# Gate pairs of a Strassen-type projection: 512-column products into seven rotating banks, copied to SBUF before they are combined

## The chip, the cores and the metric

The kernel runs on one core of a Trainium2 chip. The metric is the device time of one execution in microseconds (us); lower is better. Engines: PE (TensorE, the matmuls), DVE (VectorE), ACT (ScalarE), POOL (GpSimd) and SP (SyncE, which issues most loads).

## The reference

One decoder layer on 512 tokens of width 2048. The input projection `u @ w_in` gives, among much else, two gates of 2048 columns each:

```python
u = rmsnorm(h, g_mix[layer])
proj = u @ w_in[layer]
...
m = jax.nn.sigmoid(gate_a) * (y_a @ p_a[layer]) + jax.nn.sigmoid(gate_b) * (y_b @ p_b[layer])
h = h + m @ w_o[layer]
...
h = h + (jax.nn.silu(gate) * val) @ w_down[layer]
```

The change is in how 24 of the 32 tiles (128 columns each) of gate_a and gate_b are computed, and nowhere else.

## The kernel before, in words

Every float32 operand is split into a rounded high part and a low remainder, and a product is three matmuls: high by high, high weight by low input, low weight by high input. ACT makes the high parts, DVE subtracts to make the low ones. Four stages follow each other: the eight heads with their projections; the gates; the two branches and the output projection (lines 2049 to 2051); the feed-forward part (the largest).

**The gate pairs.** Eight gate tiles are computed plainly. The other 24 go in 12 pairs (`GATE_PAIRS`), a pair being one column tile of gate_a and one of gate_b. A pair is a 2 by 2 block product in the Strassen-Winograd form: seven products of 128x128 weight blocks (A12, A22, ... and the sums S1 to S4) with 256-token halves (B11, B21, B22 and the differences T1 to T4), instead of eight. The contraction of 2048 is walked in 8 slots of 256 (`KP`), so the stage has 96 slots (`PAIR_SLOTS`). One slot is, for seven products, three matmuls of 256 columns (`gate_slot`, lines 2289 to 2291): 21 matmuls. A pair accumulates in four PSUM banks, two products to a bank, and the next pair takes the other four (`gate_bank`).

**Weights of a slot.** SP loads a slot's blocks into one of three raw places (`g_raw`) once the low weights three slots earlier exist. Even slots arrive with their sums S1 to S4 done (448 KB, line 538); odd slots arrive with four blocks (256 KB, line 540), and DVE makes the sums in three instructions (`gate_sums`, lines 1611, 1616, 1618). Then ACT writes the high parts (`gate_hi`, line 915, which also waits until PE has finished the slot three back), and DVE the low parts (`gate_lo`, line 1622). PE waits for the low parts (`w_ready`) at the start of every slot.

**Order of the work.** Each engine runs its own program in order; a loop over the 96 slots in the ACT and the DVE program writes that order down. In slot j both handle the weights of slot j + 2, and DVE the sums of slot j + 3. A finished pair is combined during the next pair's first five slots: ACT copies one half bank (`gate_p1`, line 921), DVE runs three 256-column instructions (lines 1631, 1634, 1636), two of 512 that write the two outputs (1641, 1647) and two of 512 that scale them by the token factors (1650). POOL stores the two results (line 664).

**A wide form exists further on.** In the feed-forward part, columns from number 7 on (`WIDE`) use seven banks, one to a product. A bank's two halves hold two partial sums: one 512-column matmul takes a high weight block against [high input | low input] side by side (`wide_high`, line 2336), and one 256-column matmul adds the low weight times the high input to the first half (`wide_low`, line 2342). The halves are then added by ACT and DVE (lines 1043, 1038, 1831).

Of the kernel before, what the change touches and what calls it, by code (L numbers as in the profile page):

```python
# [22 lines left out]
F32R = mybir.dt.float32r  # L23
# [138 lines left out]
def build_program(nc, x_t, wstream, wgates, wslots, wfirst, params, out_t):  # L162
# [20 lines left out]
    R4 = R3 + KT * T  # L183
    u_hi = sb("u_hi", KT * SEQ, R1, F32R)
    u_lo = sb("u_lo", KT * SEQ, R1 + KT * T, F32R)
    m_hi = sb("m_hi", KT * SEQ, R1, F32R)
# [42 lines left out]
    t_at = [R3 + j * 4 * T for j in range(4)] + [32 * 1024, 40 * 1024, tile[0], tile[4]]  # L229
    t_hi = [sb(f"t_hi{j}", 2 * SEQ, a, F32R) for j, a in enumerate(t_at)]  # L230
    u_raw = [sb(f"u_raw{j}", 2 * SEQ, a) for j, a in enumerate(t_at)]
    t_lo = [sb(f"t_lo{j}", 2 * SEQ, a + 2 * T, F32R) for j, a in enumerate(t_at)]
    g_out = [sb(f"g_out{j}", SEQ, tile[10 + j]) for j in range(2)]
# [220 lines left out]

    def gate_bank(k):

        return 4 * ((k + 1) % 2)

# [27 lines left out]
    with nc.Block() as block:  # L486
# [221 lines left out]
        def _(act):  # L708
# [208 lines left out]
            def gate_p1(k):  # L917
                act.wait_ge(unit_done, gate_unit(k))
                if k > 0:
                    act.wait_ge(tile_out, 2 + TILES_G + GATE_TILES + 2 * k)  # L920
                act.activation(gg_sum[:, 0:HALF], bank[gate_bank(k)][:, 0:HALF], ACT.Copy).then_inc(p1_ready, 1)

# [110 lines left out]
            def low_halves(f, late):  # L1033

                if late:
                    act.wait_ge(slot_done, START_F[f] + KP)
                    act.wait_ge(s_raw_ready, f)
                    act.activation(part_list(late_sum, 4), bank_halves(EARLY, 7, 1),
                                   ACT.Copy).then_inc(low_copied, 1)
                else:  # L1040
                    act.wait_ge(early_done, f - WIDE + 1)
# [123 lines left out]
        def _(dve):  # L1165
# [459 lines left out]
            def gate_pair(k, q):  # L1625

                b0, done = gate_bank(k), 5 * k
                stores = 16 * ((GATE_TILES + 2 * k) // 2)
                if q == 0:
                    dve.wait_ge(p1_ready, k + 1)  # L1630
                    dve.tensor_tensor(gu_sum[:, :], bank[b0][:, HALF:SEQ], gg_sum[:, 0:HALF],
                                      ALU.subtract).then_inc(gate_step, 1)
                    dve.wait_ge(gate_step, done + 1)
                    dve.tensor_tensor(gv_sum[:, :], gu_sum[:, :], bank[b0 + 3][:, 0:HALF],
                                      ALU.subtract).then_inc(gate_step, 1)
                    dve.scalar_tensor_tensor(out=gg_sum[:, HALF:SEQ], in0=bank[b0 + 2][:, HALF:SEQ], scalar=-1.0,
                                             in1=gu_sum[:, :], op0=ALU.mult, op1=ALU.subtract).then_inc(gate_step, 1)
                if q == 1:
                    dve.wait_ge(gate_stored[1], stores)
                    dve.wait_ge(gate_step, done + 2)  # L1640
                    dve.tensor_tensor(g_out[1][:, :].rearrange("p (a c) -> p a c", a=2),
                                      gv_sum[:, :].unsqueeze(1).broadcast_to((P, 2, HALF)),
                                      bank[b0 + 2][:, :].rearrange("p (a c) -> p a c", a=2), ALU.add).then_inc(gate_step, 1)
                if q == 2:
                    dve.wait_ge(gate_stored[0], stores)
                    dve.wait_ge(gate_step, done + 3)
                    dve.tensor_tensor(g_out[0][:, :], bank[b0 + 1][:, :], gg_sum[:, :], ALU.add).then_inc(gate_step, 1)
                if q > 2:
                    dve.wait_ge(gate_step, done + (5, 4)[q - 3])
                    dve.tensor_tensor(g_out[q - 3][:, :], g_out[q - 3][:, :], r_tok[:, :],  # L1650
                                      ALU.mult).then_inc(tile_out, 1)

# [207 lines left out]
            def combine(n, f):  # L1860
# [6 lines left out]
                b0 = 4 * (f == 1)  # L1867
                dve.wait_ge(p1_ready, GATE_PAIRS + fn + 1)
                dve.tensor_tensor(u_sum[:, :], bank[b0][:, HALF:SEQ], g_sum[:, 0:HALF],
# [172 lines left out]
        def _(pe):  # L2042
# [225 lines left out]
            def gate_slot(j):  # L2268
                k, kp = divmod(j, KP)
                n = START_P + j  # L2270
                b0 = gate_bank(k)
                if kp == 0:
                    if k == 0:
                        pe.wait_ge(ms_ready, 3 * HEADS)
                    else:
                        pe.wait_ge(tile_out, 2 + TILES_G + GATE_TILES + 2 * (k - 1))
                if k == 0:
                    pe.wait_ge(t_kp_ready, kp + 1)
                pe.wait_ge(w_ready, n + 1)
                even, odd = 2 * kp * SEQ, (2 * kp + 1) * SEQ  # L2280
                for w, x, b, half in PRODUCTS:
                    out = bank[b0 + b][:, half * HALF:(half + 1) * HALF]
                    wh, wl = (blocks(t[j % PLACES], w) for t in (g_hi, g_lo))
# [8 lines left out]
                ins.then_inc(unit_done, 1)  # L2292

            for j in range(PAIR_SLOTS):
                gate_slot(j)
            pe.wait_ge(tile_out, 2 + TILES2 - 2)
# [251 lines left out]
```

## Time and profile before

| | |
|---|---|
| runs shown | 2771.50, 2772.21, 2772.53 us; median 2772.21 |
| profiled execution | 2771.78 us, with a span of 2770.3 us |
| PE busy | 2765.0 us (100%) |
| DVE busy | 2112.8 us (76%) |
| ACT busy | 1279.6 us (46%) |
| POOL busy | 428.1 us (15%) |
| granted TensorE clock | 1.00 |

The span runs from the first to the last instruction; the profiled execution's own time is 1.48 us more. Busy shares are means over stages. Matmuls are pipelined: the time from one start to the next, not the duration of one, is what a matmul costs a full PE.

### The profile page before, as it was taken

How to read it: one execution, taken by the hardware profiler on the slowest of the kernel's cores; microseconds unless marked ns; L12 is line 12 of the kernel's file. 1: busy time of each engine (PE TensorE's matmuls, PEld its weight loads, DVE VectorE, ACT ScalarE, POOL GpSimd, SP SyncE). 2: the span in 40 equal slices, each digit the busy share in tenths (PEclk: the TensorE clock that was granted, in tenths of full speed). 3: DMA queues.
4: the chain of work that ended last, by engine and by line, in shares of the span. 5: the costliest groups of instructions: out<-in, count | busy, mean ns of one | idle time of the engine just before them, and what ended most of it. 6: DMA issues, size and time to landing. Idle time of an engine off the chain costs nothing.

```text
span 2770.3 us, 41204 instructions
## 1 busy us (share of the span) xinstructions
PE 2765.0 (100%) x14822; PEld 2401.9 (87%) x14822; DVE 2112.8 (76%) x3539; ACT 1279.6 (46%) x1735; POOL 428.1 (15%) x579
## 2 busy tenths in 40 slices
PE   9999999999999999999999999999999999999999
PEld 7888888888889999888889988888888888888888
DVE  7776777677777877444468988888888888888884
ACT  5444443444333334333345555555555554555554
POOL 1022154324400000000100111111101111110112
PEclk9999999999999999999999999999999999999999
DMA  5464585666535555444455665666656666666667
GB/s 177 149 179 107 168 201 126 186 185 128 112 119 159 169 171 181 138 142 144 144 167 142 148 141 140 137 137 145 136 139 137 142 140 135 143 136 139 138 144 164
DMA packets 187447, 410.98 MB, mean 148 GB/s; under 512 B 22288, under 2 KB 50320, under 8 KB 186128
## 3 DMA queue, kind: packets, MB, share of 16 engines
q1 hardware_dynamic: 120240, 283.90, 33.5%
q0 software_dynamic: 67040, 124.82, 24.6%
q8 instruction: 110, 1.80, 0.3%
q14 instruction: 57, 0.47, 0.1%
HBM read 347.81 MB, written 112.72 MB: 166 GB/s over the span
## 4 chain that ended last, share of the span: by engine, by line
PE 98%; DVE 1%; DMA 0%; SPq 0%; ACT 0%; issue 0%; DVEq 0%
PE bank L2336 17%; PE bank L2049 12%; PE bank L2051 12%; PE bank L2050 12%; PE bank L2342 9%; PE bank L2433 6%; PE bank L2432 6%; PE bank L2436 6%; PE bank L2289 3%; PE bank L2290 3%; PE bank L2291 3%; PE bank L2397 2%; PE bank L2399 2%; PE bank L2398 2%; PE bank L2123 1%; DMA w_raw<-wstream 0%
## 5 line engine op out<-in xcount | busy, mean ns | idle before, releaser
L1002 ACT ACTIVATE w_hi<-w_two 128x896 fp32r<-128x896 f32 (+1 forms) x528 | 433.1, 838 | 448.7 <-DVE w_two L1794 406.4
L1801 DVE TENSOR_TENSOR w_lo<-w_two,w_hi 128x896 fp32r<-128x896 f32 (+1 forms) x528 | 496.9, 953 | 87.5 <-ACT w_hi L1002 87.4
L2336 PE MATMUL bank<-v_parts,w_hi 128*128 128x512 f32 x2072 | 503.8, 391 | 0.0
L2336 PEld LDWEIGHTS bank<-v_parts,w_hi 128*128 128x128 f32 x2072 | 379.6, 188 | 72.7
L2049 PE MATMUL bank<-u_hi,w_hi 128*128 128x512 f32 x1000 | 393.9, 394 | 0.2 <-DVE w_lo L1170 0.2
L2051 PE MATMUL bank<-u_hi,w_lo 128*128 128x512 f32 x1000 | 389.6, 390 | 0.0
L2050 PE MATMUL bank<-u_lo,w_hi 128*128 128x512 f32 x1000 | 389.4, 389 | 0.0
L696 POOL DMA_DIRECT2D out_t<-stage x168 | 142.6, 850 | 1158.5 <-ACT stage L1074 1122.6
L1170 DVE TENSOR_TENSOR w_lo<-w_raw,w_hi 128x1024 fp32r<-128x1024 f32 x189 | 230.4, 1222 | 111.9 <-ACT w_hi L714 109.8
L2342 PEld LDWEIGHTS bank<-v_parts,w_lo 128*128 128x128 f32 x2072 | 268.1, 191 | 11.5
L2342 PE MATMUL bank<-v_parts,w_lo 128*128 128x256 f32 x2072 | 271.7, 283 | 0.0
L2433 PE MATMUL bank<-s_lo,w_hi 128*128 128x512 f32 x698 | 271.6, 389 | 0.0
L2432 PE MATMUL bank<-s_hi,w_hi 128*128 128x512 f32 x698 | 271.6, 389 | 0.0
L2051 PEld LDWEIGHTS bank<-u_hi,w_lo 128*128 128x128 f32 x1000 | 187.7, 188 | 40.0
L2049 PEld LDWEIGHTS bank<-u_hi,w_hi 128*128 128x128 f32 x1000 | 187.8, 188 | 39.3 <-DVE w_lo L1170 1.1
L2050 PEld LDWEIGHTS bank<-u_lo,w_hi 128*128 128x128 f32 x1000 | 187.9, 188 | 38.0 <-issue 0.2
L714 ACT ACTIVATE w_hi<-w_raw 128x1024 fp32r<-128x1024 f32 x189 | 197.4, 1049 | 41.5 <-DMA w_raw<-wstream 41.4
L2436 PE MATMUL bank<-s_hi,w_lo 128*128 128x512 f32 x698 | 189.1, 389 | 0.0
L915 ACT ACTIVATE g_hi<-g_raw 128x896 fp32r<-128x896 f32 x96 | 91.1, 951 | 137.8 <-DVE g_raw L1618 100.1
L2436 PEld LDWEIGHTS bank<-s_hi,w_lo 128*128 128x128 f32 x698 | 131.0, 188 | 27.2
L2432 PEld LDWEIGHTS bank<-s_hi,w_hi 128*128 128x128 f32 x698 | 131.1, 188 | 27.0
L2433 PEld LDWEIGHTS bank<-s_lo,w_hi 128*128 128x128 f32 x698 | 131.1, 188 | 27.0
(310 smaller groups left out, 5244.2 us busy)
## 6 DMA issues: line engine op xcount, KB each, us to landing
w_two<-wslots SPq DMA_DIRECT2D x504, 256.0 KB, 2.7
w_raw<-wstream SPq DMA_DIRECT2D x189, 512.0 KB, 3.5
out_t<-stage POOLq DMA_DIRECT2D x168, 256.0 KB, 4.7
sums_scratch<-wfirst POOLq DMA_DIRECT2D x72, 448.0 KB, 5.8
g_raw<-sums_scratch SPq DMA_DIRECT2D x48, 448.0 KB, 3.3
g_raw<-wgates SPq DMA_DIRECT2D x48, 256.0 KB, 3.0
w_two<-sums_scratch SPq DMA_DIRECT2D x24, 448.0 KB, 3.2
sums_scratch<-sums_scratch POOLq DMA_DIRECT2D x72, 128.0 KB, 4.4
```

The costliest lines, as they stand in the source:

```text
L714: act.activation(w_hi[slot][:, :], w_raw[slot][:, :], ACT.Copy).then_inc(w_hi_ready, 1)
L1002: act.activation(w4_hi[ring][:, 0:width], w4_raw[ring][:, 0:width], ACT.Copy).then_inc(w4_hi_ready, 1)
L1170: dve.tensor_tensor(w_lo[slot][:, :], w_raw[slot][:, :], w_hi[slot][:, :].bitcast(F32), ALU.subtract).then_inc(w_ready, 1)
L1801: dve.tensor_tensor(w4_lo[ring][:, 0:width], w4_raw[ring][:, 0:width], w4_hi[ring][:, 0:width].bitcast(F32), ALU.subtract).then_inc(w4_rea ...
L2049: nc.tensor.matmul(out, wh, hi, start=first, stop=False)
L2050: nc.tensor.matmul(out, wh, lo, start=False, stop=False)
L2051: return nc.tensor.matmul(out, wl, hi, start=False, stop=last)
L2336: return nc.tensor.matmul(bank[j].rearrange("p (a c) -> p a c", a=2), w4_hi[ring][:, w * P:(w + 1) * P], both, start=kp == 0, stop=kp == K ...
L2342: return nc.tensor.matmul(bank[j][:, 0:HALF], w4_lo[ring][:, w * P:(w + 1) * P], part(v_hi[kp], x), start=False, stop=False, skip_group_ch ...
L2432: nc.tensor.matmul(out, wh, s_hi[f % 8][:, :], start=first and f == fs[0], stop=False)
L2433: nc.tensor.matmul(out, wh, s_lo[f % 8][:, :], start=False, stop=False)
L2436: ins = nc.tensor.matmul(out, w4_lo[ring][:, k * P:(k + 1) * P], s_hi[f % 8][:, :], start=False, stop=last and f == fs[-1])
```

## The change

Eleven of the twelve pairs (`WIDE_PAIRS`) take the wide form; the twelfth keeps 21 matmuls a slot. A wide slot is seven 512-column and seven 256-column matmuls. The seven banks rotate by one from pair to pair (`gate_banks`), so a new pair's first product has a free bank and each further one needs the bank that the old pair's preceding product has left. ACT copies each of the seven banks whole to SBUF (`gate_copy`, 512 columns each) as its last matmul ends, and PE's first slot of the next pair waits for these copies one by one. DVE then adds the two halves of each product in SBUF (`wide_early` for three products, `wide_late` for four) and combines as before. To let PE see high and low input as one operand, `u_hi` and `u_lo` (and `t_hi`, `t_lo`) become views of one tensor; `g_parts` lies in quarters of it that the pairs do not read. In each pair's first and seventh slot DVE's block sums stand ahead of the low weights instead of behind them.

```diff
+WIDE_PAIRS = GATE_PAIRS - 1
+SPLIT = 4
+GATE_STEPS = 7
...
-    def gate_bank(k):
-
-        return 4 * ((k + 1) % 2)
+    def gate_banks(k):
+
+        return [(2 - k + j) % 8 for j in range(7)]
+
+    def gate_copies(k):
+
+        return 7 * min(k, WIDE_PAIRS) + max(k - WIDE_PAIRS, 0)
...
+            def gate_copy(k):
+                act.wait_ge(gate_step, GATE_STEPS * k)
+                for c, b in enumerate(gate_banks(k)):
+                    if c < 6:
+                        act.wait_ge(early_done, 6 * k + c + 1)
+                    else:
+                        act.wait_ge(unit_done, gate_unit(k))
+                    act.activation(g_parts.rearrange("p (a x) -> p a x", a=2)[:, :, 2 * c * SEQ + HALF:2 * c * SEQ + SEQ],
+                                   bank[b].rearrange("p (a c) -> p a c", a=2), ACT.Copy).then_inc(p1_ready, 1)
...
             for j in range(PAIR_SLOTS):
-                if j > 0 and j % KP == 0:
-                    gate_p1(j // KP - 1)
                 if j == 0:
                     gate_hi(1)
                 if j + 2 < PAIR_SLOTS:
                     gate_hi(j + 2)
...
+                if j % KP == KP - 1 and j // KP < WIDE_PAIRS:
+                    gate_copy(j // KP)
...
+            def wide_early(k):
+
+                dve.wait_ge(p1_ready, gate_copies(k) + EARLY)
+                dve.tensor_tensor(gate_high(0, EARLY), gate_high(0, EARLY), gate_low(0, EARLY),
+                                  ALU.add).then_inc(gate_step, 1)
+
+            def wide_late(k):
+
+                dve.wait_ge(p1_ready, gate_copies(k) + 7)
+                dve.tensor_tensor(gate_high(EARLY, 7 - EARLY), gate_high(EARLY, 7 - EARLY), gate_low(EARLY, 7 - EARLY),
+                                  ALU.add).then_inc(gate_step, 1)
...
             for j in range(PAIR_SLOTS):
                 if j == 0:
                     gate_lo(1)
+                k, q = j // KP - 1, j % KP
+                first = (k >= 0 and q == 0) or (q == KP - 2 and j // KP < WIDE_PAIRS)
+                if k >= 0 and q == 0:
+                    wide_early(k)
+                if first:
+                    gate_sums(j + 3)
+                if k >= 0 and q == 0:
+                    wide_late(k)
                 if j + 2 < PAIR_SLOTS:
                     gate_lo(j + 2)
                 else:
                     split_lo(START_P + j + 2, (j + 2) % WSLOTS)
-                if j + 3 < PAIR_SLOTS and j % 2 == 0:
+                if k >= 0 and q == 0:
+                    wide_step(k)
+                if j + 3 < PAIR_SLOTS and j % 2 == 0 and not first:
                     gate_sums(j + 3)
-                if j >= KP and j % KP < 5:
-                    gate_pair(j // KP - 1, j % KP)
+                if k >= 0 and 0 < q < 4:
+                    wide_pair(k, q)
...
+                if kp == 0:
+                    gate_highs(j, 0, SPLIT)
+                    pe.wait_ge(w_ready, n + 1)
+                    gate_lows(j, 0, SPLIT)
+                    gate_highs(j, SPLIT, 7)
+                    ins = gate_lows(j, SPLIT, 7)
+                elif kp == KP - 1:
+                    pe.wait_ge(w_ready, n + 1)
+                    gate_lows(j, 0, EARLY)
+                    gate_highs(j, 0, EARLY)
+                    gate_lows(j, EARLY, 7)
+                    ins = gate_highs(j, EARLY, 7)
```

`gate_highs` are the 512-column matmuls, `gate_lows` the 256-column ones. In the slots between, even ones run their seven highs first and odd ones their seven lows first, and only the lows wait for `w_ready`. `wide_step` and `wide_pair` are the combination: one 256-column instruction in the next pair's first slot, two of 256 and one of 512 in its second, two of 512 in its third, one of 512 in its fourth.

DVE, from the seventh slot of the first pair to the first slot of the second. `g_raw` rows are block sums, `g_lo` rows low weights. Before:

```order
L1622 TENSOR_TENSOR g_lo_69<-g_raw_63,g_hi_66 128x896 [waits w_hi_ready]
L1611 TENSOR_TENSOR g_raw_61<-g_raw_61 128x256 [waits g_raw_in0]
L1616 TENSOR_TENSOR g_raw_61<-g_raw_61 128x128 [waits gw_step]
L1618 TENSOR_TENSOR g_raw_61<-g_raw_61 128x128 [waits gw_step]
L1622 TENSOR_TENSOR g_lo_67<-g_raw_61,g_hi_64 128x896 [waits w_hi_ready]
L1622 TENSOR_TENSOR g_lo_68<-g_raw_62,g_hi_65 128x896 [waits w_hi_ready]
L1611 TENSOR_TENSOR g_raw_63<-g_raw_63 128x256 [waits g_raw_in2]
L1616 TENSOR_TENSOR g_raw_63<-g_raw_63 128x128 [waits gw_step]
L1618 TENSOR_TENSOR g_raw_63<-g_raw_63 128x128 [waits gw_step]
L1631 TENSOR_TENSOR gu_sum<-bank,gg_sum 128x256 [waits p1_ready]
L1634 TENSOR_TENSOR gv_sum<-gu_sum,bank 128x256 [waits gate_step]
L1636 SCALAR_TENSOR_TENSOR gg_sum<-bank,gu_sum 128x256
```

Now:

```order
L1637 TENSOR_TENSOR g_raw_61<-g_raw_61 128x256 [waits g_raw_in0]
L1642 TENSOR_TENSOR g_raw_61<-g_raw_61 128x128 [waits gw_step]
L1644 TENSOR_TENSOR g_raw_61<-g_raw_61 128x128 [waits gw_step]
L1648 TENSOR_TENSOR g_lo_69<-g_raw_63,g_hi_66 128x896 [waits w_hi_ready]
L1648 TENSOR_TENSOR g_lo_67<-g_raw_61,g_hi_64 128x896 [waits w_hi_ready]
L1682 TENSOR_TENSOR g_parts<-g_parts 128x3x256 [waits p1_ready]
L1637 TENSOR_TENSOR g_raw_63<-g_raw_63 128x256 [waits g_raw_in2]
L1642 TENSOR_TENSOR g_raw_63<-g_raw_63 128x128 [waits gw_step]
L1644 TENSOR_TENSOR g_raw_63<-g_raw_63 128x128 [waits gw_step]
L1688 TENSOR_TENSOR g_parts<-g_parts 128x4x256 [waits p1_ready]
L1648 TENSOR_TENSOR g_lo_68<-g_raw_62,g_hi_65 128x896 [waits w_hi_ready]
L1694 TENSOR_TENSOR g_parts<-g_parts 128x256 [waits gate_step]
```

The sums of the second pair's second slot (`g_raw_61`) moved ahead of the low weights `g_lo_69`; the low weights `g_lo_68` now stand behind two waits for ACT's copies and one for a load.

ACT, at the same place. `g_hi` rows are high weights, `bank` rows copies out of PSUM. Before:

```order
L915 ACTIVATE g_hi_64<-g_raw_61 128x896 [waits unit_done,gw_sums]
L921 ACTIVATE gg_sum<-bank 128x256 [waits unit_done]
L915 ACTIVATE g_hi_65<-g_raw_62 128x896 [waits unit_done,g_raw_in1]
L915 ACTIVATE g_hi_66<-g_raw_63 128x896 [waits unit_done,gw_sums]
L915 ACTIVATE g_hi_64<-g_raw_61 128x896 [waits unit_done,g_raw_in0]
```

Now:

```order
L933 ACTIVATE g_hi_64<-g_raw_61 128x896 [waits unit_done,gw_sums]
L946 ACTIVATE g_parts<-bank 128x2x256 [waits early_done,gate_step]
L946 ACTIVATE g_parts<-bank 128x2x256 [waits early_done] x5
L946 ACTIVATE g_parts<-bank 128x2x256 [waits unit_done]
L933 ACTIVATE g_hi_65<-g_raw_62 128x896 [waits unit_done,g_raw_in1]
```

Seven copies of 512 columns stand where one of 256 stood, behind the high weights of the next pair's second slot and ahead of those of its third.

## Rows read from the trace of the kernel before

**Rows 1.** The page: span, busy time of each engine, and the chain that ended last.

```profile
span 2770.3 us, 41204 instructions
PE 2765.0 (100%) x14822; PEld 2401.9 (87%) x14822; DVE 2112.8 (76%) x3539; ACT 1279.6 (46%) x1735; POOL 428.1 (15%) x579
PE 98%; DVE 1%; DMA 0%; SPq 0%; ACT 0%; issue 0%; DVEq 0%
```

**Rows 2.** Busy time by stretch, the gate pairs: PE, PEld, DVE, ACT, POOL, clock, DMA, GB/s.

```profile
835.00:1076.00 241.00, 241.00 (x2011) 241.00 (x2010) 190.58 (x322) 100.46 (x111) 13.45 (x25) 1.00 0.54 167
```

**Rows 3.** Timeline of PE (start, us): first matmul of two slots, first after the stage.

```profile
834.74 0.28 PE L2289 MATMUL bank<-u_hi,g_hi 128*128 128x256 f32 x1
...
837.25 0.33 PE L2289 MATMUL bank<-u_hi,g_hi 128*128 128x256 f32 x1
...
1077.10 0.47 PE L2049 MATMUL bank<-y_hi,w_hi 128*128 128x512 f32 x1 [0.25 <-issue]
```

**Rows 4.** Chain that ended last (start, us): one wide feed-forward column, eight slots.

```profile
1660.88 1.59 PE bank L2336 x7
1662.46 1.67 PE bank L2342 x14
1664.14 3.20 PE bank L2336 x14
...
1678.76 1.61 PE bank L2336 x7
1680.37 0.23 PE bank L2432
```

**Rows 5.** Timeline of DVE in the gate pairs.

```profile
859.60 1.08 DVE L1622 TENSOR_TENSOR g_lo<-g_raw,g_hi 128x896 fp32r<-128x896 f32 x1
860.60 0.68 DVE L1641 TENSOR_TENSOR g_out<-gv_sum,bank 128x512 f32<-128x512 f32 x1
861.21 1.09 DVE L1622 TENSOR_TENSOR g_lo<-g_raw,g_hi 128x896 fp32r<-128x896 f32 x1
862.22 0.42 DVE L1611 TENSOR_TENSOR g_raw<-g_raw 128x256 f32<-128x256 f32 x1
862.67 0.29 DVE L1616 TENSOR_TENSOR g_raw<-g_raw 128x128 f32<-128x128 f32 x1
863.00 0.29 DVE L1618 TENSOR_TENSOR g_raw<-g_raw 128x128 f32<-128x128 f32 x1
863.21 0.68 DVE L1647 TENSOR_TENSOR g_out<-bank,gg_sum 128x512 f32<-128x512 f32 x1
```

**Rows 6.** Timeline of DVE in the wide feed-forward part.

```profile
1680.34 0.96 DVE L1831 TENSOR_TENSOR early_sum<-bank,early_sum 128x768 f32<-128x768 f32 x1 [2.37 <-ACT early_sum L1043]
1681.21 0.68 DVE L1801 TENSOR_TENSOR w_lo<-w_two,w_hi 128x512 fp32r<-128x512 f32 x1
1681.81 1.22 DVE L1831 TENSOR_TENSOR late_sum<-bank,late_sum 128x1024 f32<-128x1024 f32 x1
1682.94 0.41 DVE L1838 TENSOR_TENSOR early_sum<-early_sum 128x256 f32<-128x256 f32 x1
1683.39 0.43 DVE L1841 TENSOR_TENSOR early_sum<-early_sum 128x256 f32<-128x256 f32 x1
1683.74 0.42 DVE L1844 SCALAR_TENSOR_TENSOR early_sum<-late_sum,early_sum 128x256 f32<-128x256 f32 x1
```

**Rows 7.** Timeline of ACT: high weights and follower; one bank copy; two in a row.

```profile
1060.10 0.95 ACT L915 ACTIVATE g_hi<-g_raw 128x896 fp32r<-128x896 f32 x1 [2.15 <-DVE g_raw L1618]
1060.96 1.90 ACT L935 ACTIVATE y_hi<-y_raw 128x2048 fp32r<-128x2048 f32 x1
...
2733.02 0.58 ACT L1074 ACTIVATE stage_end<-bank 128x512 f32<-128x512 f32 x1
...
2737.58 1.09 ACT L1074 ACTIVATE stage_end<-bank 128x512 f32<-128x512 f32 x2 [0.70 <-PE bank L2436]
```

**Rows 8.** Waits in the gate pairs: total us, times, longest us.

```profile
DVE g_raw L1611 <- DMA g_raw<-wgates: 0.6, 1, 0.6
...
SPq L540 <- DVE g_lo L1622: 70.6, 46, 2.3
```

**Rows 9.** One load of an odd slot each: four views by tile, by issue time.

```profile
L540 SPq DMA_DIRECT2D g_raw<-wgates x1: 327/327/327, 867.4 to 867.4; - x1
DMA to landing us min/median/max: 4.5/4.5/4.5
...
L540 SPq DMA_DIRECT2D g_raw<-wgates x1: 328/328/328, 1048.8 to 1048.8; - x1
DMA to landing us min/median/max: 3.2/3.2/3.2
...
L540 SPq DMA_DIRECT2D g_raw<-wgates x1: 328/328/328, 897.8 to 897.8; - x1
DMA to landing us min/median/max: 2.5/2.5/2.5
...
L540 SPq DMA_DIRECT2D g_raw<-wgates x1: 328/328/328, 1038.9 to 1038.9; - x1
DMA to landing us min/median/max: 3.1/3.1/3.1
```

More of the change, by code:

```diff
@@ L918, in gate_p1 @@
                 act.wait_ge(unit_done, gate_unit(k))
[L919 to L921 removed]
+                act.activation(gg_sum[:, 0:HALF], bank[gate_banks(k)[0]][:, 0:HALF], ACT.Copy).then_inc(p1_ready, 1)
+            def gate_copy(k):
[7 more added lines that the diff above has]
+                                   bank[b].rearrange("p (a c) -> p a c", a=2), ACT.Copy).then_inc(p1_ready, 1)
             def high_sums(kp):
@@ L1642, in gate_pair @@
                                       gv_sum[:, :].unsqueeze(1).broadcast_to((P, 2, HALF)),
-                                      bank[b0 + 2][:, :].rearrange("p (a c) -> p a c", a=2), ALU.add).then_inc(gate_step, 1)
+                                      bank[b[2]][:, :].rearrange("p (a c) -> p a c", a=2), ALU.add).then_inc(gate_step, 1)
                 if q == 2:
@@ L1646, in gate_pair @@
                     dve.wait_ge(gate_step, done + 3)
-                    dve.tensor_tensor(g_out[0][:, :], bank[b0 + 1][:, :], gg_sum[:, :], ALU.add).then_inc(gate_step, 1)
+                    dve.tensor_tensor(g_out[0][:, :], bank[b[1]][:, :], gg_sum[:, :], ALU.add).then_inc(gate_step, 1)
                 if q > 2:
@@ L2270, in gate_slot @@
                 n = START_P + j
[L2271 to L2278, printed above, removed]
+                b = gate_banks(k)
                 pe.wait_ge(w_ready, n + 1)
                 even, odd = 2 * kp * SEQ, (2 * kp + 1) * SEQ
-                for w, x, b, half in PRODUCTS:
-                    out = bank[b0 + b][:, half * HALF:(half + 1) * HALF]
+                for w, x, i, half in PRODUCTS:
+                    if kp == 0 and half == 0:
+                        pe.wait_ge(p1_ready, gate_copies(k - 1) + i)
+                    out = bank[b[i]][:, half * HALF:(half + 1) * HALF]
                     wh, wl = (blocks(t[j % PLACES], w) for t in (g_hi, g_lo))
@@ L2292, in gate_slot, with gate_moving, gate_highs @@
                 ins.then_inc(unit_done, 1)
+            def gate_moving(kp, x):
+                if x >= T1:
+                    t, at_ = t_both[kp], (x - T1) * HALF
+                else:
+                    t, at_ = u_both, {B21: (2 * kp + 1) * SEQ, B22: (2 * kp + 1) * SEQ + HALF, B11: 2 * kp * SEQ}[x]
+                return t.rearrange("p (a c) -> p a c", a=2)[:, :, at_:at_ + HALF]
+            def gate_highs(j, i0, i1):
+                k, kp = divmod(j, KP)
+                for i in range(i0, i1):
+                    w, x = WIDE_PRODUCTS[i]
+                    if kp == 0 and k == 0 and i == 6:
+                        pe.wait_ge(tile_out, 2 + TILES_G + GATE_TILES - 1)
+                    if kp == 0 and k == 1 and i == 0:
+                        pe.wait_ge(tile_out, 2 + TILES_G + GATE_TILES)
+                    if kp == 0 and k > 0:
+                        pe.wait_ge(p1_ready, gate_copies(k - 1) + i)
+                    ins = nc.tensor.matmul(bank[gate_banks(k)[i]].rearrange("p (a c) -> p a c", a=2),
+                                           blocks(g_hi[j % PLACES], w), gate_moving(kp, x), start=kp == 0,
+                                           stop=kp == KP - 1, skip_group_check=True)
+                    if kp == KP - 1 and i < 6:
+                        ins.then_inc(early_done, 1)
+                return ins
@@ new lines, in gate_lows, with gate_wide @@
+            def gate_lows(j, i0, i1):
+                k, kp = divmod(j, KP)
+                for i in range(i0, i1):
+                    w, x = WIDE_PRODUCTS[i]
+                    ins = nc.tensor.matmul(bank[gate_banks(k)[i]][:, 0:HALF], blocks(g_lo[j % PLACES], w),
+                                           gate_moving(kp, x)[:, 0, :], start=False, stop=False, skip_group_check=True)
+                return ins
+            def gate_wide(j):
+                k, kp = divmod(j, KP)
+                n = START_P + j
+                if j == 0:
+                    pe.wait_ge(ms_ready, 3 * HEADS)
+                if k == 0:
+                    pe.wait_ge(t_kp_ready, kp + 1)
+                pe.wait_ge(w_hi_ready, n + 1)
+                if kp == 0:
[10 more added lines that the diff above has]
+                    ins = gate_highs(j, EARLY, 7)
+                elif kp % 2 == 0:
+                    gate_highs(j, 0, 7)
+                    pe.wait_ge(w_ready, n + 1)
+                    ins = gate_lows(j, 0, 7)
+                else:
+                    pe.wait_ge(w_ready, n + 1)
+                    gate_lows(j, 0, 7)
+                    ins = gate_highs(j, 0, 7)
+                return ins
```

58 lines of the change are left out of this document (46 added, 12 removed).

## The prediction

> **What bounds the kernel now.** I read the page first: PE is busy for the whole span and the chain that ended last is 98% PE [rows 1]. So an edit pays only if PE needs less time, and costs as soon as PE has to wait. Next I read the busy time of the gate pairs: PE 241.00 of 241.00 us at full granted clock, DVE 190.58, ACT 100.46, POOL 13.45 [rows 2]; DVE is 79% full and the only engine near a limit. The timeline of PE gives the price of a slot: from 834.74 to the end of the pairs at 1076.85 (1077.10 less the 0.25 that the next stage waits) are 242.11 us for 96 slots, 2.522 us each, 20.18 a pair [rows 3]. The chain through one wide feed-forward column gives the new form: eight slots from 1660.88 to 1680.37, 19.49 us, 2.436 a slot [rows 4]. Reader, see in these two views that both forms run gapless, so their difference is a price and not a wait. Last come the waits, for what is late by little.
>
> **The PE part.** 21 matmuls of 256 columns become seven of 512 and seven of 256. Measured: 2.522 - 2.436 = 0.086 us a slot, times 88 wide slots = **7.6 us saved**, 0.27% of the time, if PE never waits. The wide form wins because a 512-column matmul costs 1.59/7 = 0.227 us where two of 256 cost 2 x 0.120 [rows 3, 4]. The split slots (four and three products) change width more often than [rows 4]; 1.61 against 1.59 for seven highs says 0.02 a change at most, here 0. The Trainium skill, TensorE: Matmul & The Clock Gate, section Back-to-back issue gap, gives a warm matmul N/2.4 + 2.5 ns, by which two of 256 cost only 2.5 ns more than one of 512 and my estimate of the whole saving would be 88 x 7 x 2.5 ns = 1.5 us. The rows show 0.086/7 = 12 ns a product instead, and they decide.
>
> **What is added, and beside what.** Per wide pair ACT makes seven bank copies instead of one of half a bank: 0.51 from start to start (two end after 1.09, one lasts 0.58 [rows 7]). DVE adds halves, 768 columns in 0.87 and 1024 in 1.13 from start to start [rows 6]; its other combining instructions keep their widths. DVE goes from 0.79 x 20.18 = 16.0 to 18.0 us a pair, 92% of 19.49. That fits in the sum, so the question is order: DVE works its list in the written order, and `wide_late` stands in it waiting for ACT's last copy, ahead of low weights that PE and SP need.
>
> **One turn of that queue.** Let G be the start, on ACT, of the high weights of a pair's second slot (issued in the seventh copy's slot, ahead of the copies).
> 1. ACT: 0.86 until the first copy, 6 x 0.51 to the seventh, 0.58 to its end: G + 4.50 [rows 7]; `wide_late` can start at G + 4.54.
> 2. DVE meanwhile: the low weights of the first slot end at G + 1.0. SP waits for them to load the fourth slot (that is what SP waits for today too, 70.6 us in 46 waits [rows 8]). It lands L1 later, and its block sums, 0.99 [rows 5], now stand ahead of `wide_late`: G + 1.0 + L1 + 0.99.
> 3. From `wide_late` to the end of the seventh slot's low weights DVE has, from start to start: `wide_late` 1.13; low weights of five slots, four at 1.00 and the last to its end at 1.08; one set of sums 0.99; the combination, 0.34 three times, 0.61, 0.72 (the next one waits for its result), 0.61, 0.61, together 3.57 [rows 5, 6]: **10.77 us**.
> 4. SP then issues the load of the next pair's second slot (0.03); it lands L2 later; the three sums end after 1.07 [rows 5], ACT starts 0.04 later: that is the next G.
>
> So a pair cannot be shorter than (later of steps 1 and 2) + 10.77 + 0.03 + L2 + 1.11, and not shorter than PE's 19.49. In the kernel before, DVE waited for a load of this kind once in the stage, 0.6 us [rows 8]; here **landing times set the pace**.
>
> The trace has both landings, but not in this order of work, so I bound them. L1: the load follows the large one of the slot before by about 2.1 us and no store is near; ten odd loads of the trace stand like this (first 877.66, last 1059.10) and take 2.5 to 3.1 [rows 9], median 2.6; I take that, by which step 2 ends at G + 4.6, just behind step 1. L2: DVE scales the two results just before, so POOL's two stores and the large load of the first slot are under way; ten odd loads beside stores (first 867.37, last 1048.81) take 3.1 to 4.5, mean 3.35 [rows 9]; I take the mean, since a late landing is paid in full. Bounds for L2: 2.5 and 4.5.
>
> Then a pair takes 4.6 + 10.77 + 0.03 + 3.35 + 1.11 = **19.86 us**, 0.32 less than 20.18 instead of 0.69 less. PE spends the other 0.37 waiting at the bank hand-over: its sixth copy ends at G + 0.86 + 2.55 + 0.58 = G + 3.99, and PE wants that bank 2.436 + 6 x 0.227 + 4 x 0.120 = 4.28 us after the last slot's start.
>
> **Sum.** First pair 0.69; ten pairs at 0.32: 3.2; together 3.9. Three ends I bound from zero to 0.6 each and take at 0.3: the first hand-over (the first pair still carries T sums on DVE), the third slot of the narrow last pair (its low weights stand behind `wide_late`: G + 4.6 + 1.13 + 1.08 = G + 6.8, wanted at 2.436 + 2 x 2.522 = 7.48 from a start that lies up to 0.6 before G), and the start of the next stage, whose first low weights are already 0.25 late [rows 3]. The earlier block sums, the views over one tensor and the extra semaphore counts cost nothing: they add no instruction and PE covers them (order alone, no work). SP's loads and POOL's stores keep number and order. Gain: 3.9 - 0.9 = **3.0 us**. The profiled execution (2771.78) would take 2768.8; the median shown is 0.43 above it, so I forecast **2769.2**.
>
> About 0.2% (5.5 us) is what a measurement of this kernel can tell from no change. The ceiling of 7.6 is little over it, so most cases end within it.
>
> **Rivals.**
> - *The loads land as quiet ones do, PE sets the pace.* With L2 = 2.9 or less a pair takes PE's 19.49 and some 0.1 at the hand-over, 19.59, and ten times 0.59 and 0.69, less 0.6 for the ends: 6.0, median 2766.2. For it: most quiet odd loads are that quick [rows 9]. Against it: the stores are not moved away. The Trainium skill, DMA: Bandwidth & Descriptors, section Anatomy of one DMA — SWDGE (gpsimd) path, fits 2.0 us + bytes/436e3 to DMAs issued by POOL, an estimate of 2.6 for these 256 KB, by which this rival would hold. The trace's loads beside stores are all slower. Chance 0.20.
> - *Slower: the block sums moved ahead wait for a late load with DVE's whole queue behind them.* Today such a landing hides. The point from which it decides is L2 = 3.67, where the pair is 20.18 again. The stores now lie 1.6 us apart with both loads among them, closer than before. At 4.5, seen once in ten [rows 9], a pair takes 21.0: ten times 0.83 more, less 0.69, and 0.9: 8.5 slower, 2780.7. At 4.2 it is 5.5 slower. Chance 0.12.
> - *The copies come slower than 0.51 apart*, as each writes two pieces 32 KB apart, which no row shows; the bound above is their full 0.58. Then `wide_late` starts at G + 4.96 and a pair takes 20.22: nothing is gained but the first pair's 0.69, and 0.4 and the ends are lost, 2772.8. Chance 0.10.
> - *The change doesn't do what it says on PE*: a 512-column matmul costs two of 256, 0.240. Then a slot stays at 2.52, a pair at 20.18, and only the ends are left: 2772.2 to 2773.1. [Rows 4] speak against it, so 0.03. The issue-gap rule cited above would leave 1.5 us of gain here and puts the time between this case and the forecast.
> The forecast case keeps 0.55.
>
> **How the numbers follow.** Faster by over 0.2% needs the first rival nearly whole: 0.20. Slower by over 0.2% is the second: 0.12. The rest is 0.68. The range holds the forecast, the quiet case, the slow copies and L2 up to some 4.1: 2765.8 to 2776.5.
>
> **What the profile of the changed kernel would show.** Right: the wide slots run 2.436 us apart between hand-overs; PE waits some 0.3 to 0.4 us once a pair, named after ACT's copies; DVE above 88% busy in the pairs, waiting for `g_raw` loads in the seventh and first slot, where it waits for none now; pairs of 19.7 to 20.0 us. Wrong: PE waiting for low weights inside a pair; pairs at 19.5 (first rival) or above 20.2 (second); copies 0.58 apart (third); a change outside the gate pairs.

## The result, and the profile after

The changed kernel takes **2775.39 us** (median of 22 runs, 2773.71 to 2778.11), the kernel before 2772.02 (22 runs, 2771.15 to 2773.44). The ratio is **1.0012, 95% interval 1.0007 to 1.0018**: 3.4 us slower, within the 0.2% that the prediction calls no change, but on the other side of it from the 3.0 us that it forecast as gain. The profiled execution took 2773.71 us, 1.93 more than the one before.

The page of the changed kernel (span, busy time, chain that ended last):

```profile
span 2772.2 us, 40100 instructions
PE 2765.2 (100%) x14206; PEld 2368.4 (85%) x14206; DVE 2133.2 (77%) x3561; ACT 1310.1 (47%) x1801; POOL 428.0 (15%) x579
...
PE 96%; DVE 2%; DMA 1%; ACT 0%; issue 0%; SPq 0%; ACTq 0%; DVEq 0%
```

PE's share of the chain fell from 98 to 96% [rows 1]; DVE and DMA hold what it lost. The stretch of [rows 2], busy time in the same columns:

```profile
835.00:1076.00 241.00, 239.45 (x1381) 206.01 (x1380) 209.16 (x343) 129.89 (x177) 12.41 (x23) 1.00 0.53 166
```

PE is no longer busy throughout (239.45 of 241.00), DVE rose from 190.58 to 209.16 (87%), the granted clock is full. The timeline of PE, first matmul of the pairs, the end of the first pair and first matmul of the next stage:

```profile
834.31 0.39 PE L2384 MATMUL bank<-u_both,g_hi 128*128 128x512 f32 x1
...
853.47 0.86 PE L2384 MATMUL bank<-u_both,g_hi 128*128 128x512 f32 x3
...
1078.71 0.47 PE L2125 MATMUL bank<-y_hi,w_hi 128*128 128x512 f32 x1 [0.47 <-issue]
```

From the first row to the last are 244.40 us where [rows 3] show 242.36. The 2.04 us between them are the whole of the 1.93 by which the profiled executions differ. Of the three matmuls in the middle row the third, at 853.94, is the first of the second pair. The waits in the stage (total us, times, longest):

```profile
PEld bank L2384 <- ACT g_parts L946: 10.6, 31, 1.6
DVE g_raw L1637 <- DMA g_raw<-wgates: 10.4, 20, 2.0
...
PE bank L2384 <- ACT g_parts L946: 1.6, 2, 1.1
```

PE and its weight loads wait for ACT's bank copies, three times a pair, 12.2 us in all. The copies themselves are on time, seven in 3.50 us, 0.48 from start to start:

```profile
892.96 0.96 ACT L933 ACTIVATE g_hi<-g_raw 128x896 fp32r<-128x896 f32 x1 [1.39 <-DVE g_raw L1644]
893.82 3.50 ACT L946 ACTIVATE g_parts<-bank 128x512 f32<-128x512 f32 x7
```

What is late is the high weights ahead of them (the G of the prediction), which wait for DVE's block sums, which wait for a load. DVE waited for such loads 0.6 us in the stage [rows 8]; now it is 10.4 in 20. The chain that ended last, about the third pair's end (start, us, what):

```profile
887.45 4.37 DMA g_raw<-wgates
891.85 0.44 DVE g_raw L1637
...
892.93 1.01 DVE g_lo L1648
893.96 2.73 DMA g_raw<-wgates
896.71 0.44 DVE g_raw L1637
...
897.78 1.14 DVE g_parts L1688
898.92 1.00 DVE g_lo L1648
...
905.16 0.69 DVE g_out L1716
905.85 1.00 DVE g_lo L1648
906.85 0.60 DVE g_out L1716
907.45 1.01 DVE g_lo L1648
908.48 5.08 DMA g_raw<-wgates
```

This is one whole turn of DVE's queue, 887.45 to 908.48, with no PE in it. The 4.37 and 5.08 are L2, the load of the next pair's second slot; the 2.73 is L1, that of its fourth. Two of the ten L2, by tile (answers to [rows 9]):

```profile
L558 SPq DMA_DIRECT2D g_raw<-wgates x1: 328/328/328, 908.5 to 908.5; - x1
...
DMA to landing us min/median/max: 5.1/5.1/5.1
...
L558 SPq DMA_DIRECT2D g_raw<-wgates x1: 327/327/327, 950.7 to 950.7; - x1
...
DMA to landing us min/median/max: 3.4/3.4/3.4
```

In order of time the ten take 3.3, 4.4, 5.1, 3.8, 3.4, 3.9, 3.5, 3.4, 3.9 and 3.4 us, mean **3.81** where the prediction took 3.35 (the views print landings to 0.1 us; unrounded the means are 3.79 and 3.36). From the first to the last of these issues (867.47 to 1051.44) nine turns average 20.44 us; the same loads stood 20.16 apart before.

### The profile page after: what moved, and what is told of

It is laid out like the page before. It is cut to its first block, busy times and chain, and to the rows that moved or that the text cites. A ratio compares the mean times of both kernels' runs of the same rounds, so it can differ in the third digit from the quotient of the medians.

```text
span 2772.2 us, 40100 instructions
## 1 busy us (share of the span) xinstructions
PE 2765.2 (100%) x14206; PEld 2368.4 (85%) x14206; DVE 2133.2 (77%) x3561; ACT 1310.1 (47%) x1801; POOL 428.0 (15%) x579
## 4 chain that ended last, share of the span: by engine, by line
PE 96%; DVE 2%; DMA 1%; ACT 0%; issue 0%; SPq 0%; ACTq 0%; DVEq 0%
PE bank L2476 17%; PE bank L2125 12%; PE bank L2127 12%; PE bank L2126 12%; PE bank L2482 9%; PE bank L2572 6%; PE bank L2573 6%; PE bank L2576 6%; PE bank L2384 3%; PE bank L2537 2%; PE bank L2539 2%; PE bank L2538 2%; PE bank L2396 2%; PE bank L2199 1%; DVE g_lo L1648 1%; DMA g_raw<-wgates 1%
## 5 line engine op out<-in xcount | busy, mean ns | idle before, releaser
L2125 PE MATMUL bank<-u_both,w_hi 128*128 128x512 f32 x1000 | 393.9, 394 | 0.2 <-DVE w_lo L1196 0.2
L2127 PE MATMUL bank<-u_both,w_lo 128*128 128x512 f32 x1000 | 389.7, 390 | 0.0
L2126 PE MATMUL bank<-u_both,w_hi 128*128 128x512 f32 x1000 | 389.3, 389 | 0.0
L2127 PEld LDWEIGHTS bank<-u_both,w_lo 128*128 128x128 f32 x1000 | 187.7, 188 | 39.9
L2125 PEld LDWEIGHTS bank<-u_both,w_hi 128*128 128x128 f32 x1000 | 187.8, 188 | 39.0 <-DVE w_lo L1196 0.9
L2126 PEld LDWEIGHTS bank<-u_both,w_hi 128*128 128x128 f32 x1000 | 187.9, 188 | 38.2 <-issue 0.2
```

Source lines behind the costliest of these rows:

```text
L2125: nc.tensor.matmul(out, wh, hi, start=first, stop=False)
L2126: nc.tensor.matmul(out, wh, lo, start=False, stop=False)
L2127: return nc.tensor.matmul(out, wl, hi, start=False, stop=last)
```

## The experiments

| run | median, us | ratio to before, 95% interval | mean L2 | mean turn |
|---|---|---|---|---|
| before | 2771.8 to 2772.0 | | 3.35 | 20.16 |
| changed kernel | 2775.4 | 1.0012 (1.0007 to 1.0018) | 3.81 | 20.44 |
| stores later | 2769.6 | 0.9992 (0.9983 to 1.0001) | 3.13 | 19.93 |
| small load ahead | 2769.8 | 0.9993 (0.9984 to 1.0002) | 3.28 | 20.11 |
| scalings later | **2766.6** | **0.9980 (0.9971 to 0.9989)** | 3.52 | 19.69 |
| seventh slot undone | 2777.7 | 1.0022 (1.0013 to 1.0031) | 3.90 | 20.89 |
| scalings and stores later | 2767.5 | 0.9985 (0.9976 to 0.9994) | 3.45 | 19.90 |
| code moved | 2778.9 | 1.0026 (1.0016 to 1.0036) | 3.68 | 20.30 |
| stores later, small load | 2769.5 | 0.9991 (0.9981 to 1.0000) | 2.79 | 19.89 |

L2 is the mean of ten landings as the views print them, the turn that of nine, both from the one profiled execution; the experiments' medians are of 9 to 11 runs. The interval leaves out 1 for the scalings later, the seventh slot undone, the scalings and stores later and the code moved; for the other three it does not, so against the kernel before they show no clear difference. Against the changed kernel all five quicker ones are clear: their slowest run, 2771.55, lies below its quickest, 2773.71.

**Stores later.**

```diff
+                if GATE_TILES <= g < GATES - 4:
+                    pool.wait_ge(unit_done, gate_unit((g - GATE_TILES) // 2 + 1) + 1)
                 pool.dma_start(gates_dram[g // 2, g % 2, :, :], g_out[g % 2][:, :])...
```

> Edit: POOL's two stores of a wide pair wait until PE has done the first slot of the pair after the next, about 5 us after the next G, so that they lie beside neither of the two loads that DVE waits for (L1 and L2 of the prediction). All work is kept. In the profile of the changed kernel a turn is 4.68 + 10.76 + 0.03 + 3.82 + 1.11 = 20.40 us, where 3.82 is the mean of ten L2 (3.35 to 5.11). Theory A (the stores lengthen L2): L2 falls to 2.6 to 3.0; DVE has 3.07 us of other work in that time, so a turn is 19.65, 0.75 less, ten times: 2775.4 - 7.5 = 2768 (2766.5 to 2769.5), and DVE's waits for loads in the seventh slot are gone. Theory B (SP's own large load 1.6 us earlier lengthens it): L2 stays 3.5 to 4 and the time within 1.5 us of 2775.4. Theory C (the bank copies, 0.49 us apart against PE's 0.227, cost the time at the hand-over whatever DVE does): the time stays even if L2 falls.

2769.6 us, 5.8 less than the changed kernel. L2 fell to 3.13; the eight that no long instruction packet met (see code moved, below) average 2.93. One of them, by tile:

```profile
L558 SPq DMA_DIRECT2D g_raw<-wgates x1: 328/328/328, 949.7 to 949.7; - x1
...
DMA to landing us min/median/max: 2.7/2.7/2.7
```

So the stores lengthen the landing, and the landing costs time; theory C, by which the time would have stayed, falls. It came 1.6 us short of theory A's 2768: two loads still took 3.8 and 4.0, and the last pair with the start of the next stage took 22.0 us instead of 21.0, because PE waited there for low weights behind a load that landed 4.71 us after its issue at 1058.95.

**Small load ahead.**

```diff
-                    sp_.dma_start(g_raw[raw][:, :], sums_dram[j // 2, :, :])...
+                    wide = SC if j % KP == 0 and j > 0 else WC
+                    sp_.dma_start(g_raw[raw][:, 0:wide], sums_dram[j // 2, :, 0:wide])...
```

> Edit: SP's load for the first slot of each pair but the first, issued 1.6 us ahead of the load that DVE waits for, brings its four blocks alone (256 KB instead of 448); the block sums of that slot are left out and old values stand in their place, so 11 of 96 slots compute other products. Theory A (stores): L2 stays at 3.5 to 4, median within 1.5 us of 2775.4. Theory B (the large load ahead): L2 falls to 2.6 to 3.0, a turn to 19.65, median 2768 (2766.5 to 2769.5). If both loads and stores share the blame, L2 falls halfway, to 3.2 or 3.4, a turn to 19.8 to 20.0, and the median to 2770 to 2772.

2769.8 us with the stores where they were: SP's own large load 1.6 us ahead counts as much as the stores do. Theories A and B were put as alternatives, and both are right in part; the halfway case that the expectation names gave the L2 (3.28); the turn came out slightly above it (20.11), the time slightly below.

**Scalings later.** The two scalings need nothing that comes late and nobody waits for them soon, yet stood ahead of the low weights that release SP.

```diff
-                if q > 1:
-                    dve.wait_ge(gate_step, done + (7, 6)[q - 2])
-                    dve.tensor_tensor(g_out[q - 2][:, :], g_out[q - 2][:, :], r_tok[:, :],
-                                      ALU.mult).then_inc(tile_out, 1)
+                if q == 4:
+                    for i in range(2):
+                        dve.wait_ge(gate_step, done + (7, 6)[i])
+                        dve.tensor_tensor(g_out[i][:, :], g_out[i][:, :], r_tok[:, :],
+                                          ALU.mult).then_inc(tile_out, 1)
```

> Edit: the two scalings of a finished pair by the token factors (0.61 us each on DVE) move from the third and fourth slot of the next pair behind the block sums of its fifth, so behind the seventh slot's low weights, into time in which DVE waits for ACT. Step 3 is then 10.76 - 1.22 = 9.54 us, SP issues the load of the next pair's second slot 1.22 us earlier, and POOL's stores come behind that load instead of ahead of it; but the large load is then 1.0 us ahead of it instead of 1.6. My theory (one turn of DVE's queue with L2 in it sets the pair): 4.68 + 9.54 + 0.03 + L2 + 1.11 with L2 between 3.3 and 4.1 is 18.7 to 19.5, so PE's 19.49 sets the pace and some 0.1 to 0.3 is left at the hand-over: ten times 0.6 to 0.9 less than 20.39, median 2766.5 to 2769.5. If the large load ahead matters most, L2 rises to 4.1 or more and the gain is smaller, median 2770 to 2772. Theory C (the bank copies cost the time): no change, within 1.5 us of 2775.4.

**2766.6 us**, as the one-turn theory has it, and below both kernels. Its DVE about one turn:

```profile
956.92 1.22 DVE L1688 TENSOR_TENSOR g_parts<-g_parts 128x1024 f32<-128x1024 f32 x1
...
964.76 2.09 DVE L1648 TENSOR_TENSOR g_lo<-g_raw,g_hi 128x896 fp32r<-128x896 f32 x2 [0.41 <-ACT g_hi L933]
...
967.76 1.29 DVE L1717 TENSOR_TENSOR g_out<-g_out,r_tok 128x512 f32<-128x512 f32 x2
968.96 1.08 DVE L1648 TENSOR_TENSOR g_lo<-g_raw,g_hi 128x896 fp32r<-128x896 f32 x1
970.08 0.42 DVE L1637 TENSOR_TENSOR g_raw<-g_raw 128x256 f32<-128x256 f32 x1
...
975.68 1.22 DVE L1688 TENSOR_TENSOR g_parts<-g_parts 128x1024 f32<-128x1024 f32 x1
```

The five low weights that end step 3 are through at 964.76 + 2.09 = 966.85, 9.93 us after `wide_late` where it was 10.76 (0.41 of the 1.22 goes into a new wait for ACT). The scalings now fill the time in which the load is under way, and DVE waits for it 0.1 us at most at 970.08. This turn is 18.76 us (956.92 to 975.68), less than PE's 19.5: DVE can catch up after a late landing, and PE mostly sets the pace (six of its ten pairs take 19.51 to 19.54); its weight loads wait 2.0 us for the copies in the whole stage, where it was 10.6:

```profile
PEld bank L2385 <- ACT g_parts L946: 2.0, 7, 0.3
```

The edit does two things at once: step 3 is shorter by 0.83 us, and the stores come 1.9 and 2.5 us behind the load instead of 2.3 and 0.7 ahead of it (L2 3.52 instead of 3.81, with three late landings in it).

**Seventh slot undone.**

```diff
-                first = (k >= 0 and q == 0) or (q == KP - 2 and j // KP < WIDE_PAIRS)
+                first = k >= 0 and q == 0
```

> Edit: in each pair's seventh slot DVE's block sums stand behind the low weights again, as in the kernel before; the first slot keeps them ahead. The rest of the change is kept. DVE then waits in the seventh slot for ACT's high weights of the next pair's first slot, which wait until PE has finished the slot three back, and makes the sums only after. By the rows (0.95 high weights, 1.09 low weights, 1.07 sums) the next G then hangs on PE's finishing that slot and not on L2: a turn comes out at about 20.4, the same as with the sums ahead, but without DVE's waits of 0.3 to 2.0 us for loads: median 2775.5 to 2776.5, and a smaller spread between pairs (all turns within 0.2 us). Rival, as the change is meant: the sums ahead are what keeps the pair short, and without them the next G comes later by one set of low weights, 1.0 us a pair: median 2784 to 2787. Rival, as the prediction's slower case has it: the sums ahead only expose the load, and without them the pair is 19.65: 2768.

2777.7 us, 2.3 more than with the sums ahead: this half of the reordering, which the prediction called free, is worth that much. The mechanism in the expectation was wrong. DVE in that run:

```profile
976.78 2.09 DVE L1648 TENSOR_TENSOR g_lo<-g_raw,g_hi 128x896 fp32r<-128x896 f32 x2 [1.02 <-ACT g_hi L933]
978.79 0.42 DVE L1637 TENSOR_TENSOR g_raw<-g_raw 128x256 f32<-128x256 f32 x1
```

Two low weights run ahead of the sums, so these start 3.99 us after the load's issue (974.80) even where it lands earlier: a turn is 4.40 + 10.76 + 0.03 + 3.99 + 1.10 = 20.28, and five of its nine turns are 20.27 to 20.29. The late landings did not go away (5.1 and 5.3, turns of 22.15 and 22.78), and the large load ahead of them was late as well (5.5 and 5.7), whose low weights now stand first. So neither rival holds as put. The sums ahead save 0.3 to 0.4 us in a turn with a landing of 3.3 to 3.4. The two turns with late landings are 1.1 us longer without them, of which 0.75 and 0.25 are landings that came later still. But the sums ahead also cost something: the load L1 is issued later (1.0 us behind G instead of 1.0 ahead of it), and `wide_late` starts at G + 4.68 instead of G + 4.40. With landings of 3.85 and 3.87 the turn with the sums ahead is 20.31 and 20.45, longer than 20.28.

**Scalings and stores later.** Both edits above together.

> Edit: the two scalings stand behind the fifth slot's block sums (as in the run with the scalings later, 2766.6) and POOL's two stores wait until PE has done the first slot of the pair after the next (as in the run with the stores later, 2769.6). All work is kept. With the scalings later the turn of DVE's queue is below PE's 19.49 us unless a landing is late, and ten turns were 195.9 us against 194.9 for ten at PE's pace; the stores lay behind the load that DVE waits for already. So the second edit can take away 1 us at most: median 2765.5 to 2767, and all turns but those with a landing of over 4 us at 19.4 to 19.6. Rival (the stores, now 5 us after the next G, delay the loads of the slots there): 2767 to 2769.

2767.5 us, nothing gained over the scalings alone and within the rival's 2767 to 2769. Its reason, loads delayed by the moved stores, holds in part: in one turn (20.8 us) a large load issued 2.0 us behind the second store, with a long instruction packet on top, took 5.9 us. In another (20.4 us) DVE waits for a late store itself before it can write the next result:

```profile
DVE g_out L1709 <- DMA gates_scratch<-g_out: 1.8, 3, 1.2
```

**Code moved.** In every kernel of the wide form so far the second and third L2 were the longest. The view of DMA, from 910 to 911 us of the changed kernel, shows a queue that no line of the kernel issues to:

```profile
q8 instruction: 1, 0.02, 6.0%
```

Its share is of 16 engines for one us, so this one packet held one DMA engine 0.06 x 16 = 0.96 us.

```diff
+                for _ in range(114):
+                    pe.wait_ge(const_step, 0)
                 pe.wait_ge(const_step, 1)
                 for _ in range(WARM):
```

The 114 waits make 57 instructions (40157 on that run's page, 40100 on the changed kernel's).

> Edit: 57 instructions that do nothing (waits for a count of zero) at PE's start, in the 1.3 us in which PE waits for its first operand; nothing else differs from the changed kernel. In all five kernels of the wide form the second and third of the ten loads that DVE waits for (issued about 887 and 908 us) land latest, 4.4 and 5.1 us in the changed kernel against 3.3 to 3.9 for the others, and their turns are the longest, 21.03 and 21.66. Theory D: what makes these two late are packets of an instruction queue (one about every 20 to 25 us in this stage, each 0.9 to 1.5 us on one DMA engine), which lie at 887 and 910 us, in the midst of these loads. A wide slot has 28 PE instructions in 2.44 us, so 57 more ahead of them bring each such packet two slots, 5 us, earlier against the work: at 882, 905, 931, 951. The second and third load then land in 3.3 to 3.9 us and the fourth and fifth (issued about 928 and 948) in 4.2 to 5.2, and the long turns move with them. Rival E: something in the place or the addresses of these two loads: the second and third stay late. The median says little, since as many loads are hit: 2774 to 2778.

Theory D holds: in order of time the ten L2 are 3.4, 3.5, 3.4, **4.4, 4.3**, 3.6, 3.5, 3.6, 3.6 and 3.5. The third and fourth by tile:

```profile
L558 SPq DMA_DIRECT2D g_raw<-wgates x1: 328/328/328, 892.8 to 892.8; - x1
...
DMA to landing us min/median/max: 3.5/3.5/3.5
...
L558 SPq DMA_DIRECT2D g_raw<-wgates x1: 328/328/328, 933.0 to 933.0; - x1
...
DMA to landing us min/median/max: 4.4/4.4/4.4
```

And the packet, in that run's view of DMA from 932 to 933 us:

```profile
q8 instruction: 1, 0.02, 10.7%
```

The packets came at 887, 908, 933 and 955 us, not at the times expected: the pairs began 5.2 us later. Against their start they are 5 to 9 us earlier than in the changed kernel.

The median, 2778.9, lies above the 2774 to 2778 expected and 3.5 us above the changed kernel's. In the profiled executions none of this is the stage's: the waits at the start took longer than PE's idle time, the pairs began at 839.53 instead of 834.31, and lasted 243.30 us to the next stage's first matmul instead of 244.40.

The view has a second queue of this kind, q14. In the run with the scalings later, from 985 to 986 us:

```profile
q14 instruction: 1, 0.01, 7.8%
```

This packet held one engine 1.25 us, and the L2 issued at 985.6 took 4.1. Over all nine traces each of the 15 L2 of 4.0 us or more has a packet that held an engine for 0.9 us or more and began between 0.4 us ahead of the load's issue and 2.2 behind it. Packets of 0.3 to 0.5 us, and two long ones that began 2.8 and 2.9 us behind the issue, lengthened none.

**Stores later, small load.** The first two edits together.

> Edit: the stores later and the small load for each pair's first slot together (that slot's block sums are left out and old values stand in their place, so 11 of 96 slots compute other products). Each alone brought the mean of the ten L2 from 3.81 to 3.13 and 3.28. If stores and the large load are the whole of what lengthens L2 beside the instruction packets, all L2 but the second and third are 2.5 to 2.8, and those two 3.5 to 4.9; DVE's other 3.07 us then set the turns, 19.65, the two late ones apart: median 2767 to 2769. If a third thing adds to L2, most stay at 2.9 or more.

Eight L2 lie between 2.5 and 2.7, the two with a packet beside them at 3.1 and 3.8. Two of the ten:

```profile
L559 SPq DMA_DIRECT2D g_raw<-wgates x1: 328/328/328, 906.9 to 906.9; - x1
...
DMA to landing us min/median/max: 3.8/3.8/3.8
...
L559 SPq DMA_DIRECT2D g_raw<-wgates x1: 328/328/328, 947.8 to 947.8; - x1
...
DMA to landing us min/median/max: 2.6/2.6/2.6
```

So nothing else of size lengthens L2. The median, 2769.5, is a little above the 2767 to 2769 expected: most turns are 19.57 to 19.75, but three are 20.08 to 20.66: one with the L2 of 3.8, two in which L1 met a packet (it took 3.8 us at 932.2 and 3.2 at 952.9). The last pair with the start of the next stage took 22.7 us, as in the other runs with the stores later (22.0 and 22.3), instead of 21.0.

## Why the prediction was wrong

Its method held: the time is decided by one turn of DVE's queue, and the terms of that turn, all but one, came out within 0.1 us of what was worked out.

| term of the turn, us | predicted | measured |
|---|---|---|
| PE's eight slots without a wait (scalings later, 874.97 to 894.48) | 19.49 | 19.51 |
| bank copies, start to start | 0.51 | 0.48 |
| G to `wide_late` (mean of ten) | 4.60 | 4.68 |
| `wide_late` to the end of the seventh slot's low weights | 10.77 | 10.76 |
| low weights to SP's issue | 0.03 | 0.03 |
| **L2** (mean of ten, unrounded) | **3.35** | **3.79** |
| landing to the next G (the sums) | 1.11 | 1.13 |
| turn | 19.86 | 20.39 |

**The step that failed is step 4's size of L2**, "I take the mean" of ten odd loads beside stores. It took 3.35 where 3.79 was measured. Of the 0.53 us by which the turn is longer, 0.44 is L2 and 0.08 the start of `wide_late` (L1 took 2.66, not 2.6). The point at which the change turns from gain to loss was worked out as L2 = 3.67; the taken value lay below it and the measured one above.

On PE the 2.04 us of the stage divide as follows, against 20.16 a pair in the kernel before (the prediction's 20.18 has the end of the stage in it). The first pair took 19.63 us (834.31 to 853.94) instead of 20.19 and so saved 0.56, where the prediction had 0.69. The ten pairs behind it took 203.75 us, 2.15 more than ten times 20.16 instead of the 3.2 less that the prediction had. The last pair with the start of the next stage cost 0.45 more; the prediction took 0.9 for its three ends.

**Why L2 was longer.** Two reasons, of which the prediction saw half of one. The rows show the load of 907.69 before and that of 908.48 now (SPq from `wgates`), with what SP and POOL issue just ahead of it. Before:

```profile
905.75 0.33 SPq L538 DMA_DIRECT2D g_raw<-sums_scratch  x1
906.62 0.54 POOL L664 DMA_DIRECT2D gates_scratch<-g_out  x1 [16.69 <-DVE g_out L1650]
907.69 0.33 SPq L540 DMA_DIRECT2D g_raw<-wgates  x1
```

Now:

```profile
906.88 0.33 SPq L556 DMA_DIRECT2D g_raw<-sums_scratch  x1
907.75 0.54 POOL L682 DMA_DIRECT2D gates_scratch<-g_out  x1 [1.06 <-DVE g_out L1716]
908.48 0.33 SPq L558 DMA_DIRECT2D g_raw<-wgates  x1
```

- SP's large load was 1.9 us ahead of the odd one and is now 1.6; the nearest store was 1.1 ahead and is now 0.7 (it is the pair's second, which before came 1.9 behind the load; the first now lands as the load is issued). So the stores did not keep their order among the loads, though each queue kept its own. The prediction said that the transfers lie closer and put that into a rival, not into the sum. Without the loads that a long packet met, the mean was 3.23 before (nine) and 3.56 after (eight). What closeness of the large load costs is shown with the stores away: 1.6 us behind it eight L2 average 2.93, 1.0 behind it (scalings and stores later) six average 3.31. At that rate, 0.38 us for 0.6, the large load's 0.3 us here cost some 0.2 us, an estimate from these two runs, of the 0.33 by which the mean rose. That the rest is the store's is not shown: no run moves a store alone by so little.
- Long instruction packets met one of the ten before (4.53, the load at 867.4, which the prediction had counted among the loads beside stores) and two after: (4.53 - 3.23)/10 = 0.13 and (4.37 + 5.08 - 2 x 3.56)/10 = 0.23 in the means. 3.23 + 0.13 = 3.36 and 3.56 + 0.23 = 3.79.

Of the rivals, the two about landings named the term that decides. The slower one happened in part, at an L2 of 3.79 instead of its 4.5, with a quarter of its price a turn (0.21 of 0.83 us). The quiet one had the landings right that are left when stores and large load are taken away together (L2 of 2.5 to 2.7), but not the time: 2769.5 instead of its 2766.2. Slow copies and a PE without saving did not occur. The block sums ahead, which the prediction put at nothing, are worth 2.3 us the other way in the seventh slot: without them there the change would be slower still. What they are worth in the first slot is not shown.

Among the signs named ahead, PE's waits behind ACT's copies and DVE's for loads in the seventh and first slot are there (PE loses 0.9 us a pair, 20.38 less 19.51, instead of 0.3 to 0.4); the turn passed 20.2 (second rival); DVE's 87% stayed just below the 88% named. The changed kernel's runs also scatter more (4.4 us between the extremes of 22 runs, 2.3 before): this fits landings that now reach the time, but no run shows it. The profiled execution is the quickest of them, so the medians differ by more, 3.4 us, than the two traces do; where the other 1.4 lie no trace shows.

## What to carry to other kernels

When an edit puts a load's landing on an engine's in-order queue, work out the landing at which the gain is gone, and ask what each neighbour of that load adds; if the margin (here 0.3 us) is smaller than the spread of landings, forecast no gain. Then look in that queue for work that nobody waits for soon and that stands between the last use of the buffer and the load's issue: moving two scalings (and with them the stores) behind it turned 3.4 us of loss into 5.2 of gain, more than taking away the stores beside the load did alone. A wider matmul only pays if the engines around it have the slack that it takes.

## What the runs showed of the hardware

**Instruction packets and loads share the DMA engines.** Over the same stretch, 834 to 1078 us, the view of DMA has, before:

```profile
q8 instruction: 16, 0.26, 0.4%
```

and after:

```profile
q8 instruction: 11, 0.18, 0.3%
```

Each is 0.26 MB/16 = 16 KB. They came every 15.2 us before (839 to 1067) and 22.1 after (844 to 1065), where PE issues 42 and 28 instructions a slot. Each holds one DMA engine for 0.9 to 1.8 us, and the loads in flight on it land 0.8 to 1.5 us later than their like: at 869, 887 and 910 us the loads of 867.4 before, and of 887.5 and 908.5 after. The Trainium skill, Runtime: NRT & Kernel Launch, section Instruction fetch mechanics, says that instructions come in blocks of 256 by a queue of the sequencer's own; with the 2.52 and 2.55 us that a slot took on average, 256/42 x 2.52 = 15.4 us and 256/28 x 2.55 = 23.3 us are my estimates from it, and the trace agrees to within 6%. The Trainium skill calls the cost of a new block, in the same section, mostly hidden; here it shows in the load that is under way, and the measurement decides.

**A load's landing depends on what stands ahead of it on its queue and beside it on others.** The same 256 KB by SP landed in 2.6 us with neither stores nor a large load beside it, about 2.9 to 3.0 with one of the two, 3.6 with both, and 4.3 to 5.3 with a long packet of instructions on top. The Trainium skill, DMA: Bandwidth & Descriptors, section Queues, rings and completion order, says that each DMA engine takes turns between queues a packet at a time and consumes one queue's ring in order; the runs with the stores and the large load taken away one at a time agree with both halves of it, though no run shows the turns themselves.
